# Two hybrid-mixer and expert layers on one core: the start of a layer rewritten, group rows fetched by an indirect DMA, the steps of a triangular inverse reordered

### What is the reference?

```python
for l in range(DEPTH):                       # 2 layers
    h = rmsnorm(x, norm_mix_g[l])
    u_a, v_a, q_b, k_b, v_b, r_c, k_c, v_c = split(h @ w_in[l])
    y_a = chunked_spatial_gating(gelu(u_a), gelu(v_a), ...)
    y_b = dilated_attention_branch(q_b, k_b, v_b, positions)
    y_c, v_c = rwkv7_time_mix(h, r_c, k_c, v_c, ...)   # reads shift_prev(h) - h; a state over time
    gates = sigmoid(h @ w_gate[l] + b_gate[l])
    x = x + merged(gates, y_a, y_b, y_c) @ w_out[l]
    x = x + hierarchical_moe(rmsnorm(x, norm_ffn_g[l]), ...)
return rmsnorm(x, final_norm_g)
# in rwkv7_time_mix
dh = shift_prev(h) - h
xw, xa, xg = (h + dh * mu_wag[i] for i in range(3))
# in hierarchical_moe, xt = the normalised tokens, combine = the weight of each token and expert
for g in range(4):
    hid = silu(xt @ w_gate[es]) * (xt @ w_up[es])
    out = out + (hid * combine[:, es]) @ w_down[es]
```

### Which lines change?

At the start of a layer the squares of `x` are summed in four parts, each as soon as its part of `x` is final, ahead of the branch of the expert part; the number that the branch tests is read before the last group. The first three weight loads of the next layer are issued before that branch, when their slots are read for the last time, and the router's weights are loaded later in the layer. `hTh` and `hTl` come straight from PSUM, and the change from token to token reads PSUM and `hT` and replaces the transposes in place. In the inverse, VectorE writes the first level's matrix from PSUM itself, and `X` and `XT` have signals of their own, `X` first. The normalised rows are written to HBM once in a layer; the rows of the next group are fetched by an indirect DMA on GpSimd's queue and turned by 8 transposes, in segment 10 of 12.

```diff
 # TensorE, expert part
+                def turn_rows(b):
+                    for c in range(4):
+                        at = (4 * (b - 5) + c) * P
+                        mm = pe.transpose(PS[:, b, c * P:(c + 1) * P], rows_in_group[:, at:at + P], ident)
+                    return mm
+                def list_rows(b):
+                    for t in range(NT):
+                        mm = pe.matmul(PS[:, b, 0:1], pick01[:, t, :], const("token")[:, t:t + 1],
+                                       start=(t == 0), stop=(t == NT - 1))
+                    return mm
+                close_bank(6, gather(6, range(4, 8)))
-                    wait_bank(6, 0)
-                    signal(gather(6, range(4, 8)), bank_full[6])
-                        if s == 11:
-                            if more:
-                                pe.wait_ge(pick_ready, i + (layer * (NG + 1) + 2))
-                                wait_bank(5, 0)
-                                signal(gather(5, range(4)), bank_full[5])
+                        if s == 2 and more:
+                            pe.wait_ge(pick_ready, i + (layer * (NG + 1) + 2))
+                            wait_bank(7, 1)
+                            signal(list_rows(7), bank_full[7])
+                        if s == 10 and more:
+                            pe.wait_ge(group_in, i * 16 + 16 * (layer * NG + 1))
+                            for b in (5, 6):
+                                signal(turn_rows(b), bank_full[b])
 # GpSimd, behind the dense part
+                pool.wait_ge(hn_ready, NT * (layer + 1))
+                pool.dma_start(h_rows[0:S].rearrange("(t p) d -> p t d", p=P), h_nat).then_inc(h_out, 16)
+                pool.wait_ge(h_out, 16 * (layer + 1))
+                for i in range(NG):
+                    pool.wait_ge(row_ready, layer * NG + i + 1)
+                    pool.indirect_dma_start(rows_in_group, None, h_rows,
+                                            bass.IndirectOffsetOnAxis(ap=row_of[:], axis=0)).then_inc(group_in, 16)
 # VectorE, start of a layer
-                    for j in range(2):
-                        c = 4 * i + 2 + j
-                        ts(hT[:, c, :], PS[:, b, j * S:(j + 1) * S], vec[:, VG + c:VG + c + 1], None, ALU.mult)
-                    for c in (4 * i, 4 * i + 2):
-                        step(dve.tensor_tensor(hTl[:, c:c + 2, :], hT[:, c:c + 2, :],
-                                               hTh[:, c:c + 2, :].bitcast(F32), ALU.subtract))
-                for b in range(4):
-                    d, hb = PS[:, 4 + b, :].rearrange("p (c s) -> p c s", c=2), hT[:, 2 * b:2 * b + 2, :]
-                    tt(d[:, :, 1:S], hb[:, :, 0:S - 1], hb[:, :, 1:S], ALU.subtract)
+                def low(i):
+                    for c in (2 * i, 2 * i + 1):
+                        stt(hTl[:, c, :], z(c), vec[:, VG + c:VG + c + 1], hTh[:, c, :].bitcast(F32),
+                            ALU.mult, ALU.subtract)
+                def whole(i):
+                    for c in (2 * i, 2 * i + 1):
+                        ts(hT[:, c, :], z(c), vec[:, VG + c:VG + c + 1], None, ALU.mult)
+                def change(i):
+                    for c in (2 * i, 2 * i + 1):
+                        stt(d_tok(c)[:, 1:S], z(c)[:, 0:S - 1], vec[:, VG + c:VG + c + 1], hT[:, c, 1:S],
+                            ALU.mult, ALU.subtract)
+                        ts(d_tok(c)[:, 0:1], hT[:, c, 0:1], -1.0, None, ALU.mult)
 # ScalarE, end of the expert part
+                def last_squares(i, tile_jobs):
+                    load_table(ACT.Sqrt)
+                    for half, t, b, junk in ((0, 0, 7, lw[:, 0, :]), (0, 1, 5, lw[:, 1, :]), (1, 0, 6, aa[:, 0, :])):
+                        act.wait_ge(bank_read[b], base[b] + i * TILE_JOBS[b] + tile_jobs[b])
+                        signal(act.activation(junk, x[:, t, half * W:(half + 1) * W], ACT.Square,
+                                              accum_out=ss_half[half][:, t:t + 1]), sq_end)
 # SyncE
+                if layer + 1 < LAYERS:
+                    for row in PLAN.loads[layer + 1][0:RING]:
+                        load(layer + 1, row)
 # TensorE, the inverse: the levels after the first
                         for h in range(2):
                             pe.wait_ge(y_ready, (g * (LEVELS - 1) + k - 1) * 2 + h + 1)
-                            for b, which in ((4 + 2 * h, "xt"), (5 + 2 * h, "x")):
+                            pe.wait_ge(xt_ready, g * 2 * LEVELS + 2 * (k - 1) + h + 1)
+                            for b, which in ((5 + 2 * h, "x"), (4 + 2 * h, "xt")):
 # VectorE, the inverse: the first level
+                            if b < 6:
+                                tt(Nl[0][:, 4 * half + i:4 * half + 4:2, :], pair[:, :, 0:P], first_level, ALU.mult)
```

More of the change, by code:

```diff
@@ L242, in __init__ @@
             for k in range(2 * RING):
-                landed[k] += 16 * 4 * (NG + 1)
+                landed[k] += 16 * 4 * NG
+            for k in range(RING, 2 * RING):
+                landed[k] += 16 * EXPERT_LOADS // RING
+            last = lo_v + (NG - 1) * EXPERT_PIECES
+            for k in range(RING, 2 * RING):
+                freed[slots[k]] = [("lo_p", lo_p), ("lo_v", last + 2 * (EXPERT_LOADS - 2 * RING + k) + 2)]
             pieces += EXPERT_PIECES * (NG + 1)
@@ L377, in hybrid_moe_kernel, with slot_at, raw_piece @@
         at_experts = []
-        def raw_piece(ex, q):
-            r = raw_slot(ring, proj, ex["slots"][q // 2 % (2 * RING)])
+        def slot_at(ex, i, m):
+            return ex["slots"][m % RING if isinstance(i, int) and i == NG else m % (2 * RING)]
+        def raw_piece(ex, i, q):
+            r = raw_slot(ring, proj, slot_at(ex, i, q // 2))
             if SEGMENTS[q // 4 % 12][0] < 2:
@@ L518, in hybrid_moe_kernel @@
         tiles_done = sem("tiles_done")
+        sq_end = sem("sq_end")
+        zero_out = sem("zero_out")
+        h_out = sem("h_out")
+        row_ready = sem("row_ready")
+        group_in = sem("group_in")
         fin_done = sem("fin_done")
@@ L556, in gains, with router_weights @@
                     sp.dma_start(bc[:, slot, :], src.partition_broadcast(P)).then_inc(bc_in, 16)
+            def router_weights(layer):
                 for c0, n, name in ((0, 4, "router_group_w"), (4, 16, "router_expert_w")):
@@ L595, in expert_loads @@
                 start = group * (EPG * D * W)
+                alone = not isinstance(group, int) and isinstance(i, int)
                 for m in range(EXPERT_LOADS):
-                    k = m % (2 * RING)
+                    k = m % RING if alone else m % (2 * RING)
                     which, e = SEGMENTS[m // 2]
@@ L606, in expert_loads @@
                     else:
-                        due = i * EXPERT_PIECES + (ex["lo_v"] + 2 * (m - 2 * RING) + 2)
+                        due = i * EXPERT_PIECES + (ex["lo_v"] + 2 * (m - (RING if alone and m >= RING else 2 * RING)) + 2)
                         if not isinstance(group, int):
@@ L618, in _ @@
             rows(0)
+            sp.dma_start(h_rows[S].rearrange("(p n) -> p n", p=2), bias_rows[30:32, :]).then_inc(zero_out, 16)
             for layer in range(LAYERS):
                 for n, row in enumerate(PLAN.loads[layer]):
-                    load(layer, row)
+                    if layer == 0 or n >= RING:
+                        load(layer, row)
                     if n == 2:
@@ L625, in _ @@
                         lora_loads(layer)
-                    if n == 3 and layer == 0:
+                    if n == 2 and layer == 0:
                         sp.dma_start(tab[:, FIRST_COLS:], a["table"][:, FIRST_COLS:]).then_inc(table_in, 16)
@@ L629, in _ @@
                                      allow_slow_non_contiguous=True).then_inc(table_in, 16)
+                    if n == 4 and layer == 0:
                         gains(0)
@@ L641, in _ @@
                         sp.wait_ge(tilde_ready, NT * (layer + 1))
+                        router_weights(layer)
                         for slot, src in ((LNW, a["rwkv_ln_w"][layer]), (LNB, a["rwkv_ln_b"][layer]),
@@ L666, in _ @@
                     sp.wait_ge(tiles_done, layer + 1)
-                    for k in range(2 * RING):
-                        sp.sem_inc(landed[k], 16 * EXPERT_LOADS // (2 * RING))
+                    for k in range(RING, 2 * RING):
+                        sp.sem_inc(landed[k], 16 * EXPERT_LOADS // RING)
             for t in range(NT):
@@ L733, in norm_transposes @@
             def norm_transposes(n):
-                for i, bank in enumerate((2, 4, 3, 5)):
+                for i, bank in enumerate(Z_BANKS):
                     if i % 2 == 0:
@@ L890, in _ @@
                     dense_piece(layer, rest[CHUNK_BLOCKS[c]], 2)
-                    for k in range(LEVELS):
-                        n = g * LEVELS + k
+                    pe.wait_ge(n0_ready, g + 1)
+                    for h in range(2):
+                        b = 4 + 2 * h
+                        open_bank(b)
```

(133 more changed lines are left out.)

112 lines of the change are left out of this document (61 added, 51 removed).

### What did one profiled run look like?

How to read it: one execution, slowest core, us unless ns; L and a number is a source line. 1 busy time by engine, 2 the same in 40 slices (tenths; PEclk the granted TensorE clock), 3 DMA queues, 4 the chain that set the end, 5 groups by cost and what they waited for, 6 DMA issues and landing times.

```text
span 1548.2 us, 20999 instructions
## 1 busy us (share of the span) xinstructions
PE 1450.8 (94%) x7340; PEld 1178.3 (76%) x7340; DVE 969.3 (63%) x1318; ACT 851.4 (55%) x1014; POOL 446.6 (29%) x192
## 2 busy tenths in 40 slices
PE   5999999999989999999789989999999899999996
PEld 4667989777768787878655779897777687878785
DVE  6385353432359898989682933534313698989896
ACT  5453222664458687868544421226554587878684
POOL 5456333635810000000063652326358100000000
PEclk9999989999999999999889989999999999999998
DMA  9325000433649998989353240014236499989892
GB/s 293 128 74 198 28 28 28 150 102 99 215 168 330 330 377 318 344 315 355 142 165 123 61 171 28 28 33 164 84 110 215 163 327 340 338 318 355 313 359 78
DMA packets 147484, 301.82 MB, mean 195 GB/s; under 512 B 15410, under 2 KB 20762, under 8 KB 147276
## 3 DMA queue, kind: packets, MB, share of 16 engines
q1 hardware_dynamic: 147404, 300.79, 55.6%
HBM read 299.20 MB, written 1.57 MB: 194 GB/s over the span
## 4 chain that ended last, share of the span: by engine, by line
PE 75%; DVE 11%; ACT 4%; POOL 3%; issue 3%; DMA 2%; SPq 1%; DVEq 1%; ACTq 0%
PE PS L1208 11%; PE PS L1210 11%; PE PS L1209 11%; PE PS L769 7%; PE PS L771 7%; PE PS L770 7%; PE PS L918 6%; DVE arena L1637 4%; POOL wl L681 3%; PE PS L904 2%; PE PS L1127 2%; PE PS L730 2%; PE PS L806 2%; DVE PS L1637 2%; ACT wh L1323 1%
## 5 line engine op out<-in xcount | busy, mean ns | idle before, releaser
L681 POOL TENSOR_TENSOR wl<-ring,wh 128x1024 fp32r<-128x1024 f32 x160 | 390.9, 2455 | 673.3 <-ACT wh L1323 673.1
L1323 ACT ACTIVATE wh<-ring 128x1024 fp32r<-128x1024 f32 x160 | 168.5, 1058 | 197.6 <-PE PS L771 167.2
L2023 DVE TENSOR_TENSOR wl<-proj,wh 128x1024 fp32r<-128x1024 f32 x192 | 229.0, 1222 | 47.1 <-ACT wh L1520 42.6
L769 PE MATMUL PS<-wh,hTh 128*128 128x512 f32 (+1 forms) x576 | 233.6, 406 | 10.5 <-ACTq L1254 5.0
L2023 DVE TENSOR_TENSOR wl<-ring,wh 128x1024 fp32r<-128x1024 f32 x192 | 230.4, 1222 | 17.5 <-ACT wh L1520 14.1
L1520 ACT ACTIVATE wh<-ring 128x1024 fp32r<-128x1024 f32 x192 | 201.5, 1061 | 58.3 <-PE PS L1210 58.2
L1520 ACT ACTIVATE wh<-proj 128x1024 fp32r<-128x1024 f32 x192 | 200.2, 1059 | 52.9 <-PE PS L1210 43.5
L771 PE MATMUL PS<-wh,hTl 128*128 128x512 f32 (+1 forms) x576 | 224.2, 389 | 0.0
L770 PE MATMUL PS<-wl,hTh 128*128 128x512 f32 (+1 forms) x576 | 223.8, 389 | 0.0
L1208 PE MATMUL PS<-wh,hTh 128*128 128x512 f32 x512 | 202.4, 395 | 3.1 <-DVE hTl L2091 3.1
L1210 PE MATMUL PS<-wh,hTl 128*128 128x512 f32 x512 | 199.6, 390 | 0.0
(11 more groups left out here) (264 smaller groups left out, 2131.4 us busy)
## 6 DMA issues: line engine op xcount, KB each, us to landing
proj<-in_expert_w_up SPq DMA_DIRECT2D x56, 1024.0 KB, 7.1
ring<-in_expert_w_gate SPq DMA_DIRECT2D x48, 1024.0 KB, 7.3
ring<-in_expert_w_down SPq DMA_DIRECT2D x40, 1024.0 KB, 7.0
ring<-in_w_in SPq DMA_DIRECT2D x36, 1024.0 KB, 5.4
ring<-in_w_gate SPq DMA_DIRECT2D x24, 1024.0 KB, 5.2
proj<-in_expert_w_down SPq DMA_DIRECT2D x24, 1024.0 KB, 7.3
proj<-in_expert_w_gate SPq DMA_DIRECT2D x16, 1024.0 KB, 7.3
ring<-in_w_out SPq DMA_DIRECT2D x8, 1024.0 KB, 5.1
```

The costliest lines, as they stand in the source:

```text
L681: pool.tensor_tensor(wl[:, p % HL, :], ring[:, slot, i * PIECE:(i + 1) * PIECE], wh[:, p % HL, :].bitcast(F32), ALU.subtract).then_inc(lo_ ...
L769: pe.matmul(out, xh, h_[:, i, :], start=(c == 0), stop=False)
L1323: act.activation(wh[:, p % HL, :], ring[:, slot, i * PIECE:(i + 1) * PIECE], ACT.Copy)\
L2023: return dve.tensor_tensor(pieces_of(wl[:, w, :], q), raw_piece(ex_, q), pieces_of(wh[:, w, :].bitcast(F32), q), ALU.subtract)
```

### How long did it take before?

| What | us |
|---|---|
| median of 3 runs | 1545.28 |
| the profiled execution, its own time | 1550.09 |
| span of its records | 1548.2 |
| TensorE matmuls busy | 1450.8 (94%) |
| VectorE busy | 969.3 (63%) |
| ScalarE busy | 851.4 (55%) |
| GpSimd busy | 446.6 (29%) |
| 752 to 799: TensorE busy, VectorE busy | 32.56, 33.40 of 47 |
| 600 to 676 (one expert group): TensorE, VectorE, ScalarE busy | 75.12, 68.00, 59.06 of 76 |

### Faster or slower?

Change in run time: -3.1%.

The changed kernel takes 1495.28 us (median of 4 runs, 1493.31 to 1500.22) against 1544.35 us before (4 runs, 1540.6 to 1545.61). The ratio is 0.9694, with a 95% interval from 0.9662 to 0.9727: some 47 to 49 us less, and 42 to 52 us by the interval. The profiled execution took 1495.37 us, its span is 1493.6 us. The trace of before has a span of 1548.2 us, so the two traces differ by 54.6 us; the kernel before was caught in an execution 5.7 us above its median.

What follows compares the result with a forecast made beforehand. TensorE, busy 94% of the span, was taken as the bound. Terms of 17 + 13 + 8 + 3 + 12 = 53 us, cut to 48, gave 1497 us, between 1478 and 1517.

Steps and rivals of the forecast that it cites:

- Expert groups: Expert part: TensorE sets the pace; two gathers become 8 transposes and a list of rows; counted as 17 us less.
- a wait at the border of a group: Between expert groups: this wait for the bank goes too, part of some 3.2 us less a group.
- the feared stall at segment 10: Experts: writes and indirect reads queue behind expert loads, TensorE waits over 8 us a group, about 1560 us; slower 0.03.
- Start of layer 1: From the last addition to the first LoRA product, 36.7 us before: the product starts about 13 us earlier.
- its own six pieces of 2.8 us: Start of layer 1: TensorE then needs six pieces of 2.8 us before the LoRA product.
- The other step: Start of layer 1: GpSimd's SBUF reads hold up VectorE's four operations of about 2.6 us; reading PSUM should free it.
- Start of layer 0: Layer 0 has no branch and its first weights still land late: about 8 us less.
- The end: End of the kernel, with one norm: saves 3 us.
- Inverse: Triangular inverse: 2 us for each of four chunks and 0.2 us in each of 20 levels, 12 us less.
- The cut from 53 to 48 us: Whole sum: some of the 53 us is met by weight loads and GpSimd's pace in the dense part; 48 taken off.

### Why was the prediction right in the whole and wrong in two of its terms?

The forecast was 1497 us from a sum of 53 us cut to 48; 1495.28 us were measured. It had five terms. That the total came so near is in part luck, as two terms missed by the same amount in opposite directions.

**What made the kernel faster.** The 49 us have no single source. With each part put alone into the kernel before, the change to the triangular inverse took off 18.5 us (12 to 25 by the interval), the group rows by indirect DMA 17 us (8 to 26), the rounding and the token change from PSUM 10.6 us (8 to 14), and the early squares and weights 7.6 us (3 to 12). All four shorten stretches in which TensorE was the busy engine, or in which it waited for another.

**Expert groups: forecast 17 us, 13.9 us between the two traces; alone 15.6 us in the trace and 17 us in the time.** The step was that TensorE sets the pace and 3.83 us of gather matmuls become transposes. It held: 8 transposes take 0.87 us in the chain, the period of a group went from 75.8 to 73.2 us. Only the gain of some 0.6 us counted for a wait at the border of a group did not show: 3.83 less 0.87 and some 0.3 for the list of rows is the whole 2.6. The wait of 0.6 us ahead of a gather went, but TensorE's waits in the experts of a layer, leaving out the one ahead of the first gather, sum to 4.8 us in both layers before and to 4.0 and 4.8 us after. They moved to the products that add to `x`. The rows arrive 8.4 to 9.9 us after the DMA is issued, which was 36 us before their use and not 50, so the feared stall at segment 10 did not occur: the longest wait of TensorE in the expert part of layer 0 is 1.5 us, for a weight remainder.

**Start of layer 1: forecast 13 us to the first LoRA product, 6.5 us measured. The step that failed was that TensorE would be bound by its own six pieces of 2.8 us.** From its first product (746.33) to the LoRA product (766.8) 20.5 us passed and not 16.8. TensorE waited 0.7 and 2.1 us for remainders of weights, and its first products, up to 747.8, ran at the low clock. The other 2.8 us of the miss lie ahead of the first product: it came 9.7 us behind the last addition, where the forecast leaves 6.9. There ScalarE's square root stood behind the rounding of a weight piece (1.06 us), and VectorE's first scaling took 2.14 us beside GpSimd instead of 0.49. The third piece's rounding stood in ScalarE's order behind a copy that waited for VectorE. Doing the first two pieces right behind the scaling, with the root ahead of them, brought the first product to 7.9 us, but the LoRA product no nearer (31.2 us behind the last addition against 30.2). The other step held: VectorE had been held up by GpSimd. Reading PSUM and one SBUF operand, the operations that form the change from token to token took 0.49 us beside GpSimd's work, where the old ones with two SBUF operands took 2.6 us for twice the columns. The subtraction for the biases, still with two SBUF operands, took 2.92 us there. In layer 0 it took 0.68 us: it began just as one of GpSimd's remainders ended, and GpSimd's next remainder took some 2.8 us instead of 2.39. The Trainium skill, page "SBUF — State Buffer", section "SBUF: two separate sides", says that the port pair of VectorE and GpSimd is an exclusive lock held for a whole instruction, and counts a VectorE operation with two SBUF inputs among those that need it; these traces agree, with 2.92 us where GpSimd came first and 0.68 us where VectorE did.

**Start of layer 0: forecast 8 us, measured 7.1.** The first LoRA product starts at 35.8 instead of 39.9 and takes 3.67 us instead of 6.49: 2.8 of the 7 us are clock, which the forecast had not in its sum; the earlier start itself is 4.1 us, about half of the 8.

**The end: forecast 3 us, measured 3.1 us.** A square and a table load left the chain.

**Inverse: forecast 12 us, measured 21.7 us between the traces and 18.5 us alone. The term mis-sized was this one: it priced the waits and not the clock that the waits cost.** The waits gave about 14 us (3.2 to 4 us a chunk at full clock): 2 us from the order of `X` and `XT` (the inverse so far and its transpose), which makes a level 5.54 us instead of 5.99, and 1.2 to 1.7 us from the first level's matrix on VectorE. The rest is TensorE's clock. Before, TensorE stood still 1.4 us ahead of the levels, then once more for 0.5 us, and in 8 of 20 chunks of the five traces that keep the old first level its clock fell to 1.2 GHz there. Such a chunk took 4.3 to 5.9 us more. In the 12 chunks of the three traces with the new first level it never fell there; in one of them it fell earlier, among the score products, which cost some 3 us. Changing only the order of `X` and `XT` left the wait and the falls, in two of four chunks, and took off 5.7 us.

**The two misses cancelled, and that was luck.** The start of layer 1 gave 6.5 us less than forecast, the inverse 6.5 us more than forecast when alone. The cut from 53 to 48 us, for weight loads and GpSimd, had no ground in the result: the stretches between the inverse and the router, where both work, kept their length (191.54 and 191.57 us in layer 0).

### What carries over to other kernels?

Where TensorE is busy nearly all the time, two things pay when they are taken out: matmuls that only move data, as a gather by 0/1 products, and short stops inside a run of small products. Here stops of 1.4 and 0.5 us were followed by the low clock in 8 of 20 cases, each costing 4.3 to 5.9 us. When a VectorE operation of 0.5 us takes as long as the GpSimd operation beside it, look at where its operands lie, before looking for a dependence: here the operations with an operand in PSUM kept their 0.5 us. An engine that serves two chains in program order, as ScalarE does with weights and activations here, has to be followed in that order when a start-up is priced: here TensorE waited 2.1 us for a weight piece whose weights had been loaded early, as its rounding stood behind a copy.

### What did the runs show of the hardware that was not expected?

The granted clock fell behind short stops. Ahead of the first LoRA product TensorE stood still 3.1 to 4.5 us in nine of ten places with the old start (two in each trace) and 1.7 us in the tenth, and in eight of them it then took 5.05 to 6.49 us for products that take 3.67 us at 2.4 GHz. In the six places with the new start it did not stop and took 3.67 us each time. Ahead of the levels of the inverse TensorE stood still 1.4 us and then 0.5 to 0.9 us, and the clock fell behind that in 8 of 20 cases. The Trainium skill, page "TensorE: Matmul & The Clock Gate", section "Loop structure matters more than you think", says that the loop nest decides whether matmuls stay at the high clock. These traces agree in part: the new order of work, without these stops, never met the low clock at these places, but the same code with the same stops met it in 8 of 20 chunks and not in the other 12, so the order alone did not decide.

This also spreads the times of one and the same kernel. Of the 31 runs of the kernel before that stood beside the experiments, the fastest two took 1533.79 and 1537.15 us at a mean granted clock of 0.986, and the slowest 1551.55 us at 0.974. At 0.986 the changed kernel took 1495.37 us. By this estimate some 40 of the 49 us are there at an equal clock, and the remaining 9 or so are clock that the waits had cost.

An indirect DMA of 128 rows of 4 KB, on GpSimd's queue beside expert loads that keep the DMA engines 0.92 busy, took 1.16 to 1.68 us to issue and 8.4 to 9.9 us to land.
